# Sums of squares of the delta keys by one-column products, and the block inverse's first steps at other places

### What is the reference?

```python
def l2norm(x):
    return x * lax.rsqrt(jnp.sum(x * x, axis=-1, keepdims=True) + L2_EPS)

def chunk_gated_delta_rule(q, k, v, g, beta):
    ...
    g = jnp.cumsum(g, axis=-1)
    k_beta = k * beta[..., None]
    v_beta = v * beta[..., None]
    ...
    decay = jnp.exp(jnp.where(causal, g[..., :, None] - g[..., None, :], -jnp.inf))
    a = jnp.where(strict, jnp.einsum("bhncd,bhnsd->bhncs", k_beta, k) * decay, 0.0)
    eye = jnp.eye(CHUNK, dtype=q.dtype)
    t_inv = lax.linalg.triangular_solve(eye + a, jnp.broadcast_to(eye, a.shape),
                                        left_side=True, lower=True)
    ...

def gated_deltanet_mixer(x, w_in, conv_w, a_log, dt_bias, norm_w, w_out):
    ...
    qkv = jax.nn.silu(causal_depthwise_conv(qkv, conv_w))
    q, k, v = jnp.split(qkv.astype(jnp.float32), [GDN_KEY_DIM, 2 * GDN_KEY_DIM], axis=-1)
    rep = GDN_V_HEADS // GDN_K_HEADS
    q = jnp.repeat(l2norm(q.reshape(bsz, t, GDN_K_HEADS, GDN_HEAD_DIM)), rep, axis=2)
    k = jnp.repeat(l2norm(k.reshape(bsz, t, GDN_K_HEADS, GDN_HEAD_DIM)), rep, axis=2)
    ...
```

### What does the change do?

The key norms' sums of squares come from products of the squared keys with a column of ones, as the queries' did (`delta_k_sums`, four products a set), and ScalarE squares the keys too. VectorE's four reads of a diagonal become one addition of epsilon. The first step of level 16 (`w16`) is made in the middle of a tile's 24 products (`delta_amid`), of slot 14 for set 0 and of p = 12 for the others; before, it stood behind the tile of slot 13 and of p = 11. `t16` follows that tile. For set 0, `w32` stands in the middle of the next tile. The copies of `u16` go from VectorE to ScalarE.

```diff
--- before.py
+++ after.py
@@ -48,12 +48,13 @@
 LAST = 8 * SETS
 FIRST_Z, Z = LAST, 15
 SLOTS_D = FIRST_Z + Z
+W16_AT = (13, 12)
 ROWS_AT = 4
 TURNED_AT = 9
 SCALED_AT = {41: (0, 1), 42: (2, 3), 44: (4, 5)}
 MAT_PITCH = NB * (BLK * P + BLK)
 DELTA_STEPS = {
-    "l16_sum": ("w", "t", "u"), "l16": ("w", "t", "u"),
+    "l16_sum": ("w", "t", "u"), "l16": ("w", "t"), "t32": ("u16", "t1", "t3"),
     "l32_sum": ("w", "t", "u"), "l32": ("w1", "w3", "u1", "u3"), "l64_sum": ("w", "u"), "l64": ("w", "u"),
     "new_sum": ("r0", "s1", "ks", "r1"), "new": ("v0", "s1", "v1"),
 }
@@ -1280,10 +1281,10 @@
                     if n:
                         act.wait_ge(d["v_turned"], 2 * n)
                 act.activation(dst, conv[:, sl, :], ACT.Silu).then_inc(d["activated"], 1)
-                if KSET <= j < 2 * KSET:
+                if j < 2 * KSET:
                     act.wait_ge(d["activated"], t + 1)
                     if n:
-                        act.wait_ge(d["norm_sums"], n)
+                        act.wait_ge(d["norm_sums"], 2 * n)
                     act.activation(qk_sq[:, j, :], dst, ACT.Square).then_inc(d["squared"], 1)
 
             def delta_z(s, f):
@@ -1385,6 +1386,14 @@
                 act.activation(blk_tt[lanes(n), :].rearrange("p (j i) -> p j i", j=BLK),
                                blk_t[lanes(n), :].rearrange("p (i j) -> p j i", i=BLK), ACT.Copy) \
                     .then_inc(d["turned_blocks"], 1)
+
+            def delta_u16(n):
+                act.wait_ge(*reached("l16_sum", n, "u"))
+                for r in range(4):
+                    rs, cs = slice(32 * r, 32 * r + BLK), slice(32 * r + BLK, 32 * r + 32)
+                    last = act.activation(mats(tri_t[n % 2])[rs, :, cs],
+                                          bank[1][rs, 0:P].rearrange("p (m n) -> p m n", m=MATS), ACT.Copy)
+                last.then_inc(d["t32"], 1)
 
             def delta_t32(n):
 
@@ -1464,6 +1473,8 @@
 
             def delta_result(n, o):
                 p = o - late(n)
+                if p == W16_AT[n > 0] + 1:
+                    delta_u16(n)
                 if p == 14:
                     delta_t32(n)
                 if p == 15:
@@ -2112,17 +2123,11 @@
             def delta_k_norms(n):
 
                 nk = KSET * CHUNKS
-                dve.wait_ge(d["kk"], KSET * (n + 1))
+                dve.wait_ge(d["norm_sums"], 2 * n + 1)
                 if n:
                     dve.wait_ge(d["k_root"], n)
-                if n >= 2:
-
-                    dve.wait_ge(*reached("l64_sum", n - 2, "w"))
-                for i in range(nk):
-                    last = dve.tensor_tensor_reduce(out=mats(amat[n % 2])[:, i, :], in0=bank[2][:, i * P:(i + 1) * P], in1=ident,
-                                                    scale=1.0, scalar=EPS, op0=ALU.mult, op1=ALU.add,
-                                                    accum_out=k_norm[:, 0, i:i + 1])
-                last.then_inc(d["norm_ms"], 1)
+                dve.tensor_scalar(k_norm[:, 0, :], bank[6 if n > 1 else 3][:, 0:nk], EPS, None, ALU.add) \
+                    .then_inc(d["norm_ms"], 1)
                 dve.wait_ge(d["norm_ms"], 2 * n + 1)
                 link(dve.reciprocal(k_norm[:, 2, :], k_norm[:, 0, :]))
                 hs = slice(SET * n, SET * (n + 1))
@@ -2135,7 +2140,7 @@
             def delta_q_norms(n):
 
                 nk = KSET * CHUNKS
-                dve.wait_ge(d["norm_sums"], n + 1)
+                dve.wait_ge(d["norm_sums"], 2 * n + 2)
                 dve.tensor_scalar(o_eps[:, nk * n:nk * (n + 1)], bank[3][:, nk:2 * nk], EPS, EPS * P, ALU.add, ALU.mult) \
                     .then_inc(d["norm_ms"], 1)
 
@@ -2177,11 +2182,6 @@
                 for r in range(4):
                     rs, cs = slice(32 * r, 32 * r + 32), slice(32 * r, 32 * r + BLK)
                     last = dve.tensor_tensor(mats(tri)[rs, :, cs], mats(tri)[rs, :, cs], by(bank[6][rs, 0:P]), ALU.add)
-                last.then_inc(d["l16"], 1)
-                dve.wait_ge(*reached("l16_sum", n, "u"))
-                for r in range(4):
-                    rs, cs = slice(32 * r, 32 * r + BLK), slice(32 * r + BLK, 32 * r + 32)
-                    last = dve.tensor_copy(mats(tri_t[n % 2])[rs, :, cs], by(bank[1][rs, 0:P]))
                 last.then_inc(d["l16"], 1)
 
             def delta_w32(n):
@@ -2249,11 +2249,9 @@
                     delta_qg(n)
                 if o == 7:
                     delta_qmat(n)
-                if p == (11 if n else 12):
-                    delta_w16(n)
-                if p == 12:
+                if p == W16_AT[n > 0]:
                     delta_t16(n)
-                if p == 13:
+                if p == 13 and n:
                     delta_w32(n)
                 if p == 14:
                     delta_u32(n)
@@ -2266,6 +2264,11 @@
                 lo_to(first_panel[s] + 3)
                 delta_gates(s)
                 for t in range(SLOTS_D):
+                    for n in range(SETS):
+                        if t - 8 * n - late(n) == W16_AT[n > 0]:
+                            delta_w16(n)
+                        if t - late(0) == 14 and n == 0:
+                            delta_w32(n)
                     if t < LAST and t != 2:
                         delta_read(s, t)
                     if 1 <= t <= LAST:
@@ -2314,7 +2317,7 @@
                 pe.matmul(dst, w_hi, a_lo, start=False, stop=False, skip_group_check=True)
                 return pe.matmul(dst, w_lo, a_hi, start=False, stop=stop, skip_group_check=True)
 
-            def up(s, p, turn, dst, prepare=None, free=None):
+            def up(s, p, turn, dst, prepare=None, free=None, amid=None):
 
                 slot = p % RING
 
@@ -2329,6 +2332,8 @@
                         last.then_inc(free, 1)
                     if k == KT - 1:
                         last.then_inc(panel_used, 1)
+                    if k == KT // 2 - 1 and amid is not None:
+                        amid()
 
             def turn_x(s):
 
@@ -2695,7 +2700,7 @@
 
                 if t >= 2:
                     pe.wait_ge(d["tile_read"], t - 1)
-                up(s, first_panel[s] + 1 + t, None, bank[4 + t % 2][:, 0:S])
+                up(s, first_panel[s] + 1 + t, None, bank[4 + t % 2][:, 0:S], amid=lambda: delta_amid(t))
 
             def delta_z(s, f):
 
@@ -2703,7 +2708,16 @@
                     pe.wait_ge(d["tile_read"], LAST - 1 + f)
                 else:
                     pe.wait_ge(gate_scaled, first_block[s] + f - 1)
-                up(s, up_panel(s, f, 0), None, bank[4 + f % 2][:, 0:S])
+                up(s, up_panel(s, f, 0), None, bank[4 + f % 2][:, 0:S], amid=lambda: delta_amid(FIRST_Z + f))
+
+            def delta_amid(t):
+
+                for n in range(SETS):
+                    p = t - 8 * n - late(n)
+                    if p == W16_AT[n > 0]:
+                        delta_w16(n)
+                    if p == 14 and n == 0:
+                        delta_w32(n)
 
             def delta_rows(s, n):
 
@@ -2731,9 +2745,20 @@
                                          start=True, stop=True)
                 last.then_inc(d["norm_sums"], 1)
 
+            def delta_k_sums(n):
+
+                pe.wait_ge(d["squared"], 2 * KSET * n + KSET)
+                if n == 1:
+
+                    pe.wait_ge(d["norm_ms"], 2)
+                elif n:
+                    pe.wait_ge(d["exponent"], KSET * (n + 1))
+                    pe.wait_ge(d["eg"], KSET * (n + 1))
+                norm_sums(n, bank[6 if n > 1 else 3], range(KSET))
+
             def delta_q_sums(n):
 
-                pe.wait_ge(d["squared"], KSET * (n + 1))
+                pe.wait_ge(d["squared"], 2 * KSET * (n + 1))
                 pe.wait_ge(d["norm_ms"], 2 * n + 1)
                 norm_sums(n, bank[3], range(KSET, 2 * KSET))
 
@@ -2797,6 +2822,7 @@
 
                     pe.wait_ge(d["exponent"], KSET * (n + 2))
                     pe.wait_ge(d["eg"], KSET * (n + 2))
+                    pe.wait_ge(d["norm_ms"], 2 * n + 3)
                 tt = mats(tri_t[n % 2])
                 pe.wait_ge(*reached("l16", n, "w"))
                 for m in range(MATS):
@@ -2825,7 +2851,7 @@
 
             def delta_t32(n):
                 pe.wait_ge(*reached("l32", n, "w3"))
-                pe.wait_ge(*reached("l16", n, "u"))
+                pe.wait_ge(*reached("t32", n, "u16"))
                 tt = mats(tri_t[n % 2])
                 for m in range(MATS):
                     for i, r in enumerate((1, 3)):
@@ -2841,7 +2867,7 @@
                 last.then_inc(d["l32_sum"], 1)
 
             def delta_w64(n):
-                pe.wait_ge(d["t32"], 2 * (n + 1))
+                pe.wait_ge(*reached("t32", n, "t3"))
                 pe.wait_ge(*reached("l32", n, "u3"))
                 for m in range(MATS):
                     last = pe.matmul(bank[6][64:, 64 * m:64 * m + 64], mats(amat[n % 2])[0:64, m, 64:],
@@ -2885,7 +2911,7 @@
                 pe.wait_ge(d["qmat"], KSET * (n + 1))
```

(14 more changed lines are left out.)

### What does the profiler show before the change?

One profiled execution on the slowest core, in us unless ns is written; L12 is line 12 of the kernel. 1 busy time (PEld: TensorE's weight loads), 2 busy tenths in 40 slices (PEclk: granted clock), 3 DMA queues, 4 the chain that ended last, 5 costly groups with the idle time before them and its releaser, 6 DMA issues.

```text
span 1991.4 us, 41716 instructions
## 1 busy us (share of the span) xinstructions
PE 1960.9 (98%) x15682; PEld 1827.8 (92%) x15682; DVE 1399.7 (70%) x2392; ACT 1095.6 (55%) x1828; POOL 125.2 (6%) x204
## 2 busy tenths in 40 slices
PE   9999999999999999999999999999999899999998
PEld 7999999989999999999999999999998899989997
DVE  6687877766788877666667766566658877577655
ACT  5665555556654655554454544454447778565443
POOL 2031000000040000000000000000000432000000
PEclk9999999999999999999999999999999899999999
DMA  9433665554335555465546455555554544455552
GB/s 304 159 128 128 218 210 187 187 171 149 128 117 190 200 186 186 156 212 189 190 155 217 151 203 186 188 173 189 187 190 149 159 129 143 161 173 195 190 186 80
DMA packets 117817, 348.51 MB, mean 175 GB/s; under 512 B 23288, under 2 KB 35912, under 8 KB 117184
## 3 DMA queue, kind: packets, MB, share of 16 engines
q1 hardware_dynamic: 114960, 335.23, 50.2%
q0 software_dynamic: 2736, 11.59, 1.8%
HBM read 340.81 MB, written 5.96 MB: 174 GB/s over the span
## 4 chain that ended last, share of the span: by engine, by line
PE 88%; DVE 5%; ACT 2%; DMA 2%; issue 1%; POOL 1%; SPq 0%; DVEq 0%; ACTq 0%; POOLq 0%
PE bank L2313 27%; PE bank L2315 27%; PE bank L2314 27%; ACT whi L990 1%; PE bank L2603 1%; DMA relay<-arena 1%; DMA arena<-relay 1%; DVE conv L2037 1%; DVE wlo L1536 1%; DVE arena L1575 1%; POOL arena L971 1%; POOL arena L973 1%; PE bank L2347 1%; PE bank L2576 0%; PE bank L2564 0%
## 5 line engine op out<-in xcount | busy, mean ns | idle before, releaser
L2313 PE MATMUL bank<-xhi,whi 128*128 128x256 f32 x3368 | 957.7, 284 | 5.2 <-DVE wlo L1536 2.5
L2314 PE MATMUL bank<-xlo,whi 128*128 128x256 f32 x3368 | 943.6, 280 | 0.0
L2315 PE MATMUL bank<-xhi,wlo 128*128 128x256 f32 x3368 | 942.9, 280 | 0.0
L1536 DVE TENSOR_TENSOR wlo<-raw,whi 128x1024 fp32r<-128x1024 f32 x621 | 750.1, 1230 | 205.9 <-ACT whi L990 202.8
L2313 PEld LDWEIGHTS bank<-xhi,whi 128*128 128x128 f32 x3368 | 635.7, 189 | 20.2 <-issue 4.9
L2314 PEld LDWEIGHTS bank<-xlo,whi 128*128 128x128 f32 x3368 | 636.3, 189 | 5.7
L990 ACT ACTIVATE whi<-raw 128x1024 fp32r<-128x1024 f32 x621 | 632.3, 1045 | 12.0 <-DMA raw<-panels 6.4
L2315 PEld LDWEIGHTS bank<-xhi,wlo 128*128 128x128 f32 x3368 | 635.7, 189 | 0.0
L2313 PE MATMUL bank<-whi,hhi 128*128 128x512 f32 x688 | 272.7, 396 | 0.0
L2315 PE MATMUL bank<-whi,hlo 128*128 128x512 f32 x688 | 271.1, 394 | 0.0
L2314 PE MATMUL bank<-wlo,hhi 128*128 128x512 f32 x688 | 270.4, 393 | 0.0
(11 more groups left out here) (376 smaller groups left out, 1752.4 us busy)
## 6 DMA issues: line engine op xcount, KB each, us to landing
raw<-panels SPq DMA_DIRECT2D x621, 512.0 KB, 3.5
arena<-w_in POOLq DMA_DIRECT2D x2, 2048.0 KB, 10.5
arena<-relay SPq DMA_DIRECT2D x8, 512.0 KB, 5.1
arena<-gains_in POOLq DMA_DIRECT2D x6, 512.0 KB, 4.0
relay<-arena POOLq DMA_DIRECT2D x4, 512.0 KB, 9.3
relay<-arena SPq DMA_DIRECT2D x4, 512.0 KB, 3.2
x<-x_in SPq DMA_DIRECT2D x1, 1024.0 KB, 5.1
arena<-bias_table POOLq DMA_DIRECT2D x8, 128.0 KB, 8.0
```

What stands on the lines that cost most here:

```text
L1536: dve.tensor_tensor(wlo[slot][:], raw[slot][:], whi[slot][:].bitcast(F32), ALU.subtract) \
L2313: pe.matmul(dst, w_hi, a_hi, start=start, stop=False, skip_group_check=True)
L2314: pe.matmul(dst, w_hi, a_lo, start=False, stop=False, skip_group_check=True)
L2315: return pe.matmul(dst, w_lo, a_hi, start=False, stop=stop, skip_group_check=True)
```

### How fast was the old version?

| what | value |
| --- | --- |
| time, median of 3 runs | 1994.26 us (1992.69 to 1995.27) |
| the profiled execution's own time | 1993.23 us |
| its span | 1991.4 us |
| TensorE (PE) busy | 1960.9 us, 98% |
| VectorE (DVE) busy | 1399.7 us, 70% |
| ScalarE (ACT) busy | 1095.6 us, 55% |
| GpSimd (POOL) busy | 125.2 us, 6% |
| mean granted clock of TensorE | 0.994 |
| TensorE's share of the chain that ended last | 88% |

### Faster or slower?

The edit cost 0.67% of the run time.

The changed kernel took 2006.89 us, median of 4 runs (2005.75 to 2008.99), beside 1993.47 us for the kernel before in the same runs: 13.4 us more, ratio 1.0067, 95% interval 1.0050 to 1.0085. The forecast was 1988.7 us.

A forecast was written before the change was run, and what follows sets the result against it. TensorE was taken to bound the kernel in the delta stage, waiting on a chain through VectorE, DMA relays and GpSimd. 4.1 us added, 7.2 and 2.5 removed: 5.6 us less, so 1988.7 us, range 1983 to 1994.

The forecast's parts named there:

- moving VectorE's 16 small copies and the extra squares to ScalarE: Delta stage, copies and key squares moved from VectorE to ScalarE: said to cost nothing, since TensorE waits for neither.
- set 0's long wait of 4.7 us for the relay: Set 0, second level's first products: TensorE arrives 2.3 us later, which hides about 2.4 us of the 4.7.
- strongest way to a slower time: Relay still last, clock still falls, wait only moves, 4.1 us of products plus wait for ScalarE's squares: 1999 us; slower 0.10.
- The wait of 1.1 us for VectorE's diagonal reads: Key norms in the delta stage: this first wait goes, 1.1 us, as one short instruction replaces four reads.
- The products' own cost: Four one-column products on TensorE for each of four sets: 4.1 us added straight onto the bounding engine.
- The clock: Granted clock behind the long wait and the first one: shorter waits give 2 to 3 us back.
- The two small waits for the relay: Delta stage, second level's first products moved into mid-tile: the two short relay waits, 2.0 us, are hidden.

### Why was the prediction wrong?

The forecast was 5.6 us less (1988.7 us, range 1983 to 1994); measured were 13.4 us more (2006.89 us; ratio 1.0067, interval 1.0050 to 1.0085).

**The main cause** is where the copies of `u16` stand in ScalarE's order. There the next tile's tap (ScalarE's first step of the convolution) comes first, and it waits for that tile's last product. TensorE then waited 3.1, 1.7 and 3.1 us for the copies. The granted clock was 0.86 over the 12 us around the first of them, and 0.79 over the 16 us that hold the last one and a stop of 2.6 us ahead of it. With the same copies on the same engine, only at the end of the slot ahead of the tap, those waits were gone (0.7 us for another copy of ScalarE stood in the place of the 1.7), the clock was 1.00 in the first stretch and 0.89 in the second, where the stop stayed, and the kernel took 1998.80 us, ratio 1.0012 (1.0002 to 1.0021); with them on VectorE it took 1997.59 us, ratio 1.0013 (1.0003 to 1.0022). That is 9 to 11 of the 13 us: 13.4 less 4.3 by the medians, 0.0055 of 1994 by the ratios.

The other 2 to 4 us are not traced to one cause. In the kernel with the copies ahead of the tap (its fastest execution, which alone has a trace) they come in by set 1's output, 4.0 us late: a stop of TensorE of 2.58 us that names no releaser and a clock of 0.89 over 16 us with it, an estimated 1.8 us. The kernel before has neither there.

**The step that failed first**: "moving VectorE's 16 small copies and the extra squares to ScalarE costs nothing, since TensorE waits for neither". In the kernel before, TensorE waited for the copies nowhere because VectorE made them right behind the sum that they read. The absence of a wait says that a result was early in the old order. It says nothing about another queue's order. The tap and its dependence stand in the code, and the trace before shows ScalarE idle ahead of that very tap (0.88 us, until VectorE's read let it start at 1586.81 us); both could have been read. The Trainium skill (PSUM — Partial Sum Buffer, Engine vs sequencer instructions) states that ScalarE's queue is strictly first in, first out. The trace agrees: ScalarE idled 2.15 us with the copies' input ready.

**The step that failed second**: set 0's long wait of 4.7 us for the relay was to shrink by about 2.4 us, as TensorE would arrive 2.3 us later. TensorE did make other work first, but that work was set 1's query sums, whose square was no earlier than the relay: it ended at 1571.81 us, the relay let `w16` start at 1571.51. So the wait kept its length under another name, 4.3 us after the change and 5.0 us with only the places of `w16`, `t16` and `w32` moved, norms and copies as before. The time of the latter was 1995.44 us, ratio 1.0009 (1.0000 to 1.0018), and not the several microseconds less that the sum credited. With the query sums moved a slot on as well, the wait broke into 0.9, 1.4 and 2.7 us, 5.0 together, in the fastest execution, and by its runs the kernel was no faster (ratio 1.0026, interval 1.0016 to 1.0036). In the kernel before, VectorE is busy 15.7 and ScalarE 15.4 of the 18 us from 1555 to 1573, so there is little room there for what TensorE waits for to come sooner; no run tests that. The prediction named this outcome, later places that only move the wait behind other steps, as part of its strongest way to a slower time.

**The wait of 1.1 us for VectorE's diagonal reads** was to go, and that was right as a mechanism: it went, and TensorE stood 1.9 us ahead at 1543 us. By 1555 us the lead was gone: TensorE waited 0.7 and 1.0 us for VectorE's reads of tiles. In the kernel before, VectorE was busy 11.65 of these 12 us: a lead over a full engine is not kept.

**The products' own cost**, 4.1 us straight onto the path, depends on what stands around them. Added to the kernel before with nothing else, they gave 1994.74 us, ratio 0.9999 (0.9989 to 1.0008), so there the term was too high. With the places moved and the copies on VectorE the ratio was 1.0009 without them and 1.0013 with them, within the noise. In the changed kernel, with the copies on ScalarE, taking them out gave 2004.03 us, ratio 1.0046 (1.0029 to 1.0063) in place of 1.0067, some 4 us, though the intervals overlap. One set of them seems to be absorbed by a wait: with the places moved, TensorE waited 5.0 us for the squares without the products and 4.2 us with them. What pays for the others the runs don't separate.

**The clock** was to give back 2 to 3 us behind the first wait and the long one. There it gave back a little more, by an estimate from the windows (length times the missing share): 0.91 before and 1.00 after from 1530 to 1550 us are 1.8 us, and 0.82 and 0.88 from 1560 to 1588 us are 1.7 us, although a wait of nearly the same length stayed. Why the second drop was shorter is open. What the forecast left out are the new drops, 1.7 us behind the wait for `u16` (0.86 over 12 us) and 3.4 us around set 1's output (0.79 over 16 us), of which 1.8 us stayed when the copies stood ahead of the tap. It had also sized the old drop too small: 0.76 and 0.77 over 11 us each are 5.2 us and not about 3; the wait itself ended at 1571.5 us, and the clock from 1568 to 1572 was still 0.97.

**The two small waits for the relay** went as said, 2.0 us of them down to 0.4. From 1500 to 1760 us, stops with no releaser grew ("issue", in the middle of `t16`'s products): 1.0 us before, 2.6 after, 4.6 with the copies on VectorE. Why is open; it was not isolated. The strongest way to a slower time had named a new wait for ScalarE, but for the squares and at 1999 us, and the copies were not in it.

### What carries over to other kernels?

When a small copy moves to a less busy engine, ask what that engine's program has ahead of it, and whether that item waits for the very stretch of work that the copy should overlap. Put the copy right behind the point where its input is ready, ahead of the next item that waits. Before crediting a long wait, move in thought the instruction that waits, and check when the inputs of the next one arrive: waits that end within a microsecond of each other must all be removed together. And when two kernels are compared by windows of the trace, set the windows to the same work and not to the same time: here the same drop of the clock came 6 us earlier in one kernel, and a window at a fixed time shows it as gone.

### What did the runs show of the hardware?

Stops of TensorE that wait for no semaphore appear in the middle of dense runs of 32x16 products: 2.64 us between the records of one group of 64 in the kernel after, 2.57 and 2.05 us with the copies on VectorE, 2.58 us with the copies ahead of the tap, 1.23 us in the fastest run with the query sums moved. Four of these five stand ahead of the same 13 last records of set 1's `t16`. The Trainium skill (Runtime: NRT & Kernel Launch, Instruction fetch mechanics) states that each engine fetches its instructions in blocks of 256 by a DMA queue of its own, mostly hidden. The traces fit that without showing it. In the kernel after, the instruction queue moved one packet of 0.02 MB at 1663.7 us, 0.2 us into the stop; with the copies ahead of the tap it did so at 1658.2 us, 0.4 us into the stop. But the kernel before moved such a packet at 1657.0 us with no stop beside it. No run here separates the fetch from another cause. The kernels with the moved places show 1.2 to 4.7 us of stops from 1500 to 1760 us, some of them between the products of a tile, where the kernel before shows 1.0 and the kernel before with the products alone 0.3.
